# Up-projections of feed-forward groups 1 to 10 in four PSUM banks of 264 columns in place of three of 352

### What does this kernel compute?

```python
def conv_ffn(h, conv_buf, w_up, b_up, conv_w, conv_b, w_down):   # h: frames x 1024
    T = h.shape[1]
    u = h @ w_up + b_up                                          # 1024 -> 5632
    ctx = jnp.concatenate([conv_buf.astype(u.dtype), u], axis=1)
    uc = conv_b + sum(conv_w[j] * ctx[:, j:j + T] for j in range(CONV_W))
    a, g = jnp.split(uc, 2, axis=-1)
    return (a * jax.nn.gelu(g)) @ w_down, ctx[:, T:]             # 2816 -> 1024
```

### What does the change do?

The number of frame stretches and their width now depend on the group: three of 352 for group 0, four of 264 for groups 1 to 10. The order of the bank fills, the waits on banks, the matmuls and ScalarE's evictions follow. The down-projections keep three stretches of 352.

```diff
+NU = 4
+UBW = T // NU
...
-            order += [("u", j, i, n) for i in (2 * h, 2 * h + 1) for n in range(NT)]
+            order += [("u", j, i, n) for i in (2 * h, 2 * h + 1) for n in range(NU)]
...
+        def up_cols(j):
+            return (NT, NW) if j == 0 else (NU, UBW)
...
-        def pieces(n):
-            a, b = n * NW, (n + 1) * NW
+        def pieces(n, w=NW):
+            a, b = n * w, (n + 1) * w
...
             def up(j, i, n):
-                p = PANEL["u", j, i]
+                p, nw = PANEL["u", j, i], up_cols(j)[1]
...
-                        last = mm(to, w[:, wi, k * P:(k + 1) * P], XA[:, xi, k, n * NW:(n + 1) * NW],
+                        last = mm(to, w[:, wi, k * P:(k + 1) * P], XA[:, xi, k, n * nw:(n + 1) * nw],
...
-                        for n in range(NT):
+                        for n in range(NU):
                             up(j, i, n)
...
-                src = bank(("u", j, i, n))
-                for a, b, s in pieces(n):
-                    last = A(ub[:, i, 2 + a + 2 * s:2 + b + 2 * s], src[:, a - n * NW:b - n * NW], ACT.Identity,
+                src, nw = bank(("u", j, i, n)), up_cols(j)[1]
+                for a, b, s in pieces(n, nw):
+                    last = A(ub[:, i, 2 + a + 2 * s:2 + b + 2 * s], src[:, a - n * nw:b - n * nw], ACT.Identity,
...
-                    for n in range(NT):
+                    for n in range(up_cols(j)[0]):
                         up_take(j, i, n)
```

More of the change, by code:

```diff
@@ L309, in bank @@
             b = BANK[key][0]
-            return acc[:, b, 0:NW] if b < NT else px[:, b - NT, 0:NW]
+            w = up_cols(key[1])[1] if key[0] == "u" else NW
+            return acc[:, b, 0:w] if b < NT else px[:, b - NT, 0:w]
         def ready(key):
@@ L394, in split @@
                 elif p in TAIL_PANELS:
-                    pool.wait_ge(*ready(("u", FG - 1, 3, NT - 1)))
+                    pool.wait_ge(*ready(("u", FG - 1, 3, NU - 1)))
                     if p >= PANEL["d", FG - 1, 0]:
@@ L405, in split @@
                         kind, j, i = [key for key in PANEL if PANEL[key] == used][0]
-                        pool.wait_ge(*ready((kind, j, i if kind == "u" else 4 * i + 3, NT - 1)))
+                        pool.wait_ge(*ready((kind, j, i, up_cols(j)[0] - 1) if kind == "u" else (kind, j, 4 * i + 3, NT - 1)))
                 to = weights(p)
```

### Where does the old version spend its time?

How to read it: one execution, slowest core, us unless ns; L and a number is a source line. 1 busy time by engine, 2 the same in 40 slices (tenths; PEclk the granted TensorE clock), 3 DMA queues, 4 the chain that set the end, 5 groups by cost and what they waited for, 6 DMA issues and landing times.

```text
span 1878.7 us, 28973 instructions
## 1 busy us (share of the span) xinstructions
PE 1842.8 (98%) x11799; PEld 1771.6 (94%) x11799; DVE 997.5 (53%) x1779; ACT 599.2 (32%) x1289; POOL 543.8 (29%) x306
## 2 busy tenths in 40 slices
PE   8999999999999999999999999999999999999996
PEld 6999888888999999899999999999999999999996
DVE  4837875674332234264345768436446545544477
ACT  3213444533222233243121563222222222222335
POOL 0432212212222222233336344333333323323320
PEclk9999999999999999999999999999999999999998
DMA  9543321113333344265343002111111111111102
GB/s 390 170 143 110 114 92 71 56 60 109 124 110 108 121 125 119 80 212 204 104 142 123 12 1 68 45 45 46 45 45 47 53 48 46 46 45 45 46 33 85
DMA packets 78749, 173.29 MB, mean 92 GB/s; under 512 B 9156, under 2 KB 42308, under 8 KB 78488
## 3 DMA queue, kind: packets, MB, share of 16 engines
q1 hardware_dynamic: 55112, 119.63, 19.6%
q10 hardware_dynamic: 23504, 51.80, 7.8%
HBM read 139.18 MB, written 32.24 MB: 91 GB/s over the span
## 4 chain that ended last, share of the span: by engine, by line
PE 93%; DVE 3%; DMA 1%; ACT 1%; DVEq 1%; issue 1%; ACTq 0%; POOL 0%; SPq 0%; POOLq 0%
PE acc L448 38%; PE px L718 17%; PE acc L718 10%; PE px L728 8%; PE acc L728 5%; PE px L695 2%; PE px L519 1%; PE acc L695 1%; PE px L548 1%; PE px L531 1%; PE px L545 1%; PE px L621 1%; PE px L620 1%; PE px L619 1%; PE px L533 1%; PE acc L757 1%
## 5 line engine op out<-in xcount | busy, mean ns | idle before, releaser
L448 PE MATMUL acc<-x_hilo_a,w_hilo 128*128 128x352 f32 x4032 | 664.4, 324 | 2.3 <-ACT x_c L839 1.7
L448 PEld LDWEIGHTS acc<-x_hilo_a,w_hilo 128*128 128x128 f32 x4032 | 643.0, 188 | 10.6 <-issue 9.9
L408 POOL CAST w_hilo<-w_raw 128x1024 fp32r<-128x1024 f32 x130 | 145.7, 1121 | 1173.9 <-PE acc L448 625.1
L410 POOL TENSOR_TENSOR w_hilo<-w_raw,w_hilo 128x1024 fp32r<-128x1024 f32 x130 | 334.6, 2574 | 10.4
L718 PE MATMUL px<-x_hilo_a,w_hilo 128*128 128x352 f32 x1968 | 319.7, 323 | 0.0
L718 PEld LDWEIGHTS px<-x_hilo_a,w_hilo 128*128 128x128 f32 x1968 | 315.9, 189 | 0.5 <-issue 0.5
L718 PE MATMUL acc<-x_hilo_a,w_hilo 128*128 128x352 f32 x1200 | 194.2, 321 | 0.0
L718 PEld LDWEIGHTS acc<-x_hilo_a,w_hilo 128*128 128x128 f32 x1200 | 191.4, 188 | 0.0
L728 PE MATMUL px<-ffn_act,w_hilo 128*128 128x352 f32 x864 | 145.2, 322 | 0.0
L728 PEld LDWEIGHTS px<-ffn_act,w_hilo 128*128 128x128 f32 x864 | 139.1, 188 | 0.2
L1457 DVE SCALAR_TENSOR_TENSOR c_state<-c_state,stage,px 128x257 f32<-128x257 f32 x36 | 17.3, 482 | 207.2 <-PE px L621 207.2
(11 more groups left out here) (247 smaller groups left out, 2187.4 us busy)
## 6 DMA issues: line engine op xcount, KB each, us to landing
w_raw<-in_w_panels SPq DMA_DIRECT2D x141, 512.0 KB, 3.5
z_spill<-stage ACTq DMA_DIRECT2D x41, 528.0 KB, 2.7
adaT_ring<-in_w_adaT SPq DMA_DIRECT2D x32, 512.0 KB, 4.6
stage<-z_spill ACTq DMA_DIRECT2D x20, 528.0 KB, 5.3
ada_ring<-in_w_ada SPq DMA_DIRECT2D x16, 512.0 KB, 13.7
zc<-z_spill SPq DMA_DIRECT2D x8, 1024.0 KB, 9.7
x_c<-in_x SPq DMA_DIRECT2D x8, 528.0 KB, 15.2
x_c<-in_x ACTq DMA_DIRECT2D x8, 528.0 KB, 3.9
```

Source lines behind the costliest of these rows:

```text
L408: nc.gpsimd.tensor_copy(to[:, 0, :], raw[:, s, :]).then_inc(w_hi, 1)
L410: nc.gpsimd.tensor_tensor(to[:, 1, :], raw[:, s, :], to[:, 0, :].bitcast(F32), ALU.subtract).then_inc(w_ready, 1)
L448: last = mm(acc[:, n, 0:NW], whl[:, slot, wi, k * P:(k + 1) * P], rhs[:, xi, k, n * NW:(n + 1) * NW], start=(k == 0 and j == 0), stop=(k = ...
```

### How long did it take before?

| | before |
|---|---|
| time, median of 3 | 1875.77 us (1875.14 to 1876.61) |
| span of the profiled execution | 1878.7 us |
| TensorE matmul busy | 1842.8 us, 98% of the span, 11,799 matmuls |
| TensorE weight load busy | 1771.6 us, 94% |
| VectorE busy | 997.5 us, 53% |
| ScalarE busy | 599.2 us, 32% |
| GpSimd busy | 543.8 us, 29% |
| share of TensorE in the chain that ended last | 93% |
| of it the up-projection (line 718) | 27% |

### What did the forecast say?

The prediction took TensorE to bound the kernel where the change acts: 3,840 x 121.6 = 466.9 us against 2,880 x 158.2 = 455.6 us, 11.3 us more on about 1876 us, giving 1888 us, range 1879 to 1912.

### Faster or slower?

Run time went up by 0.6%.

| | before | after |
|---|---|---|
| time, median of 3 | 1875.77 us (1875.14 to 1876.61) | 1887.57 us (1885.69 to 1888.81) |
| ratio, 95% interval | | 1.006 (1.0041 to 1.008) |
| span of the profiled execution | 1878.7 us | 1883.8 us |
| TensorE matmuls | 11,799 | 12,759 |
| ScalarE evictions of the up-projection, with their cut last pieces | 176 | 216 |

The account below looks back on a forecast made before the run.

Parts of the forecast that it names:

- All columns stay, 960 matmuls are added, and all of it is on the chain: Feed-forward on TensorE: 4 x 264 = 3 x 352 columns, 2,880 matmuls become 3,840, with no idle time to hide them.
- The fixed price is 11.6 ns: Feed-forward matmuls: each with its weight load costs 11.6 ns beside its columns, so 121.6 ns at 264 columns; 11.3 us more.
- The weight loads keep up at 122 ns: Up-projection weight loads: four score transposes about 122 ns apart suggested loads just about keep up with 264-column matmuls.
- a floor at 127 ns: Up-projection: if the load stream cannot go below 127 ns per matmul, the change costs 32 us; no chance given.
- one at 158 ns: Up-projection: if weight loads already set the 158.2 ns per matmul, the change costs 152 us; chance a few per cent.
- ScalarE's fourth eviction costs nothing: Up-projection: ScalarE evicts four smaller tiles instead of three, busy about half a slice or less; no wait on banks expected.
- The way to end not slower, a price in proportion to columns: Feed-forward matmuls: the 11.6 ns scales with columns, time stays about 1876 us; chance of within 0.2% 0.10, faster 0.04.
- 1888 us: Whole kernel: forecast time after the change, range 1879 to 1912 us; chance of slower by over 0.2% 0.86.

### Why was the prediction right?

The main cause of the measured outcome: TensorE, which bounds this stretch without a gap, pays about 12 ns for each matmul with its weight load beside its columns, and the change gives it 960 more of them for the same columns. It is shown by the distances from start to start, 159.0 ns for 352 columns and 121.5 ns for 264, which make 0.215 us for each of 40 feature tiles, 8.6 us; by the stretch of the trace that holds all of the changed part, 691.16 us before and 700.00 us after, and 4.7 us more where only groups 6 to 10 were changed; and by a kernel with other widths and the old count, where the price stayed at 12 to 13 ns from 352 down to 240 columns.

Point by point:

- *All columns stay, 960 matmuls are added, and all of it is on the chain.* Right. With evictions and banks left alone and 960 of the matmuls cut in two of 176 columns, the time rose by 69 us, and the spacing of the matmuls accounts for 67 of them.
- *The fixed price is 11.6 ns, from one matmul per 158.2 ns.* Right in kind. The 158.2 ns took the 316 of a 50 us window for starts, but two of them had started before it and only reached in; 314 in 50 us are 159.2 ns, and runs counted in the timeline give 159.0 ns. So the price is 12.3 ns at 352 columns and 11.5 ns at 264 (11.9 ns where a kernel kept three banks and took 264 of the 352 columns). The small difference between the two widths matters: 11.3 us were forecast for the sum, while 3,840 x 11.5 less 2,880 x 12.3 ns makes 8.7 us, and the stretch grew by 8.8 us.
- *The weight loads keep up at 122 ns; a floor at 127 ns would cost 32 us, one at 158 ns 152 us.* Right that they keep up, but with more room than the 122 ns told that were read from four transposes: in runs of matmuls with 128 to 208 columns the distance is 111.6 to 111.7 ns, and 264 columns lie 10 ns above that. The 188 ns of a load's record, longer than the distance of two matmuls, is not its throughput. The Trainium skill, page "TensorE: Matmul & The Clock Gate", section "LDWEIGHTS (loading the stationary operand)", gives columns / 1.2 ns for a load, 107 ns for 128; the measured floor is 5 ns above that. The same page, section "Back-to-back issue gap", gives columns / 2.4 + 2.5 ns for the gap of matmuls by themselves and says that in a stream of loads and matmuls both set the spacing. By the formula alone the change would cost 2.4 us (an estimate, 960 x 2.5 ns); the measured price of about 12 ns shows that it does not hold for these pairs.
- *ScalarE's fourth eviction costs nothing.* Right: with 40 evictions more and nothing else changed the time moved by a ratio of 1.0005 (0.9995 to 1.0015), the stretch took 691.16 us as before, and TensorE waits for nobody in it.
- *The way to end not slower, a price in proportion to columns.* It did not happen: that would be 9.2 ns at 264 columns, and 11.5 to 11.9 ns were measured.
- *1888 us.* The median was 1887.57 us. The closeness is in part luck: the changed stretch carries 8.8 us, 2.5 us less than forecast, and the other 3 us of the first comparison's +11.8 us are most likely spread from run to run outside it. When the two kernels were compared again on another chip, the ratio gave +9.6 us.

What stays open is what in the pair of weight load and matmul takes the 12 ns; no run here separates the two. Nor is it shown that the weight loads set the floor of 111.7 ns; no run had a load without its matmul or another size of load in this stretch. One trace narrows it: where the granted clock was half (1.2 GHz), the same 352-column matmuls came 293 ns apart, which is their columns and nothing on top (see the last section).

### What carries over to other kernels?

Where TensorE is full, cost a retiling by the count of matmuls as well as by columns. Here each matmul with its own weights cost its columns plus 12 ns, and in a run of narrow ones not less than 111.7 ns each. So 352 columns were cheaper than 264 (wider ones were not run), and matmuls under some 240 columns cost far more (69 us for 960 matmuls cut in two of 176). Take the price from start to start within a run of one kind in the timeline; neither the busy share, the length of a record, nor the count of a window gives it. And where executions differ by more than the effect, compare the stretch between two marks that hold the change: it gave 8.8 us twice, where the medians gave 11.8 and 10.6 us. Forty more evictions were free on ScalarE, which is busy for about a quarter of the time there.

### What did the runs show of the hardware?

At the full clock the spacing has two regimes with a sharp corner: columns / 2.4 GHz + 12 to 13 ns down to 240 columns (112.2 ns), and flat at 111.6 to 111.7 ns at 208, 176 and 128. These f32 matmuls of rounded operands are no dearer per column at 240 columns than at 352; below that the floor hides it.

The executions of one kernel differ by up to 6 us, and the granted clock goes with it: in 13 executions of the kernel before on one chip the time ran from 1874.45 us at a mean clock of 0.997 to 1880.67 us at 0.993. After TensorE's gaps at the layer norm ahead of the feed-forward half (1.26 and 1.71 us) the execution of before that was profiled ran the next block of 24 matmuls from 1096.85 to 1103.26 us, 267 ns each in the mean (start us, us, group, idle time before):

```profile
1093.53 0.83 PE L704 MATMUL px<-ln_sums,ones 128*128 128x352 f32 x2 [1.26 <-DVE ln_sums L1564]
1096.06 1.51 PE L707 MATMUL px<-ln_sums,ones 128*128 128x352 f32 x2 [1.71 <-DVE ln_sums L1542]
1096.85 6.57 PE L718 MATMUL px<-x_hilo_a,w_hilo 128*128 128x352 f32 x24
```

In the profile after, behind gaps of 1.22 and 1.71 us, the same block took 4.08 us (the next group starts at 1099.74 us):

```profile
1095.66 4.24 PE L724 MATMUL px<-x_hilo_a,w_hilo 128*128 128x352 f32 x24
```

The windows from 1090 to 1110 us show a granted clock of 0.75 and 0.91 before and 1.00 and 1.00 after. That the gaps are alike and the dip is not shows that the dip comes in some executions and not in others. It belongs to neither kernel: when the kernel after was profiled once more, it had it too, with a granted clock of 0.66 from 1095 to 1100 us and 5.05 us for the block.

Inside the dip of before the price of a matmul can be read at the lower level:

```profile
1097.70:1101.50 3.80, 3.80 (x15) 3.80 (x15) 1.30 (x3) 2.75 (x5) 0.00 (x0) 0.50 0.00 0
```

The matmul that runs as this window opens started at 1097.67 us, and the thirteenth after it at 1101.48 us: 293 ns each. At 1.2 GHz 352 columns take 293.3 ns, so the 12 ns that stand on top at the full clock do not show at half of it.
